# A hybrid attention and RWKV-7 layer on eight cores: adaLN sums on TensorE, compact RWKV states summed in PSUM, preparation steps one tick earlier

## The edit

In project: all eight rows of w_ada are summed on TensorE. The column c_k is spread to 32 equal columns `CB`; for each k four matmuls write four groups of 32 output partitions with 512 moving columns each, summed over k in one PSUM bank. ScalarE copies the bank, TensorE turns it by four transposes, and `AM`, `BM` are read from there. Six places instead of five; the slot 0 weights are loaded after row 3, the constants with the identity after row 5. All x blocks are normed by VectorE, all low parts made by VectorE, and of the modulations ScalarE takes the odd k.

In scan: the steps, and the duos of pairs 2 and 3, come one and two ticks earlier. `blocks_turned` follows the pair's third step in its own tick (before, it stood first in the next one, the same place in VectorE's order), `inverses_turned` ends the tick ahead of the pair's first duo. Only the two 64x64 diagonal parts of A are made, and ScalarE copies them, scaled with `keep`. B is no longer made by itself: `pass_on` sums it, and A times the last state, in PSUM. All seven states of a pair are kept, each 128x64; the flags `snap` and `back` are multiplied into the own r (`RES`), and `apply_state` sums over the seven.

```diff
-        ADA = 5
+        in_left = 6
                 for k in range(KD):
-                    if k >= ADA and k - ADA in ROWS_BY_PE:
-                        sp.wait_ge(p_ada, ROWS_BY_PE.index(k - ADA) + 1)
-                    elif k >= ADA:
-                        sp.wait_ge(d_acc, 2 * ROWS_BY_DVE.index(k - ADA) + 2)
+                    if k >= in_left:
+                        sp.wait_ge(p_ada, k - in_left + 1)
...
+                    if k == 3:
+                        sp.dma_start(WR[:, 0], w_slots[0]).then_inc(s_w[0], 16)
+                    if k == 5:
+                        sp.dma_start(CST[:, :], consts[:, 0:KEPT]).then_inc(s_ident, 16)
...
+                act.wait_ge(p_ada, KD)
+                act.activation(MODS, PS[:, 6, :], ACT.Copy).then_inc(a_mods, 1)
+                act.wait_ge(d_mod, 2)
+                modulate(1)
+                for k in range(0, KD, 2):
+                    h_high(k)
+                    if k + 3 < KD:
+                        modulate(k + 3)
+                    h_high(k + 1)
...
+                dve.wait_ge(a_rs, 1)
+                dve.reciprocal(RSTD[:, :], RSTD[:, :]).then_inc(d_rs, 1)
                 dve.wait_ge(d_rs, 1)
-                for k in NORMED_BY_DVE:
+                for k in range(KD):
+                    dve.wait_ge(s_x[k], 16)
                     dve.tensor_tensor(X[:, k], X[:, k], RSTD[:, :], ALU.mult).then_inc(d_xn, 1)
...
+                groups = [slice(32 * j, 32 * j + 32) for j in range(4)]
+                pe.wait_ge(d_cb, 1)
+                for k in range(KD):
+                    pe.wait_ge(s_ada[k], 16)
+                    for j, rows in enumerate(groups):
+                        m = pe.matmul(PS[rows, 6, :], CB[:, k], WA[k][:, j * HALF:(j + 1) * HALF], start=(k == 0), stop=(k == KD - 1))
                     m.then_inc(p_ada, 1)
+                pe.wait_ge(a_mods, 1)
+                pe.wait_ge(s_ident, 16)
+                for j in range(4):
+                    m = pe.transpose(PS[:, 7, j * P:(j + 1) * P], MODS[:, j * P:(j + 1) * P], cst("ident"))
                 m.then_inc(p_mod, 1)
...
-BEGIN = [t0 + 2 * j for t0 in (0, 10, 22, 32) for j in range(NDUO)]
-STEPS_AT = {7: 6, 9: 7, 13: 8, 17: 9, 19: 10, 23: 11}
-FIRST_STEP, FIRST_RATES_AT = 6, 5
-SUBSTITUTE_AT = {1: (0, 9), 2: (14, 21), 3: (24, 31)}
+BEGIN = [t0 + 2 * j for t0 in (0, 10, 20, 30) for j in range(NDUO)]
+STEPS_AT = {6: 6, 8: 7, 12: 8, 16: 9, 18: 10, 22: 11}
+FIRST_STEP, FIRST_RATES_AT = 6, 4
...
+                        if stage == 5 and not own(d):
+                            e = maps(d)
+                            act.wait_ge(p_tb[u], sum(not own(x) for x in range(u, d + 1, RING)))
+                            if e >= 4:
+                                act.wait_ge(p_ch, chain_count(e - 4))
+                            for c, pos in enumerate(chunks_of(d)):
+                                act.activation(TB[:, e % 4, c], PS[:, bank(d), c * HD:(c + 1) * HD], ACT.Copy, scale=g["prm"]("keep", pos)).then_inc(a_tb, 1)
...
+                            dve.tensor_tensor(RES[:, 0:OTHERS], RE[:, 0].unsqueeze(1).broadcast_to((P, OTHERS, CH)),
+                                              g["prms"]("snap", 0, OTHERS).unsqueeze(2).broadcast_to((P, OTHERS, CH)), ALU.mult)
+                            dve.tensor_scalar(RES[:, OTHERS], RE[:, 1], g["prm"]("back"), None, ALU.mult).then_inc(d_res, 1)
...
-                            dve.scalar_tensor_tensor(out=ST[:, :], in0=S[:, :], scalar=EM2[:, p, pos:pos + 1], in1=B, op0=ALU.mult, op1=ALU.add).then_inc(d_st, 1)
...
-                            dve.scalar_tensor_tensor(out=S[:, :], in0=PS[:, 7, 0:P], scalar=g["prm"]("keep", pos), in1=ST[:, :], op0=ALU.mult, op1=ALU.add).then_inc(d_s, 1)
...
-                            dve.scalar_tensor_tensor(out=SF[:, :], in0=S[:, :], scalar=g["prm"]("snap", pos), in1=SF[:, :], op0=ALU.mult, op1=ALU.add).then_inc(d_sf, 1)
+                            dve.scalar_tensor_tensor(out=S[:, pos], in0=S[:, pos - 1], scalar=EM2[:, p, pos:pos + 1], in1=mapped,
+                                                     op0=ALU.mult, op1=ALU.add).then_inc(d_s, 1)
...
-                        pe.matmul(o[:, 0:P], wu[:, 0:P], TOK[:, p % 2, pos, 0], start=True, stop=True)
-                        pe.matmul(o[:, P:2 * P], TOK[:, p % 2, pos, 0], wu[:, P:2 * P], start=True, stop=False)
-                        last = pe.matmul(o[:, P:2 * P], TOK[:, p % 2, pos, 1], VT[:, pos, p, :], start=False, stop=True)
+                        for h in range(2):
+                            last = pe.matmul(PS[halves(h), bank(d), c * HD:(c + 1) * HD], solved(d)[:, (4 * c + h) * HD:(4 * c + h + 1) * HD],
+                                             m["TOK"][p % 3][:, pos, 0, halves(h)], start=True, stop=True)
...
+                    for h in range(2):
+                        last = pe.matmul(mapped[halves(h)], tok[:, pos, 0, halves(h)], solved(d)[:, (4 * c + 2 + h) * HD:(4 * c + 3 + h) * HD], start=True, stop=False)
+                    for h in range(2):
+                        last = pe.matmul(mapped[halves(h)], tok[:, pos, 1, halves(h)], VT[:, pos, p, halves(h)], start=False, stop=(pos == 0))
                     if pos:
-                        pe.matmul(PS[:, 7, 0:P], TB[:, e % 2, 2 * c * P:(2 * c + 1) * P], S[:, :], start=True, stop=True).then_inc(p_ch, 1)
+                        pe.wait_ge(a_tb, n + 1)
+                        for h in range(2):
+                            last = pe.matmul(mapped[halves(h)], TB[halves(h), e % 4, c], S[halves(h), pos - 1], start=False, stop=True)
+                    last.then_inc(p_ch, 1)
...
-                    for z, state in enumerate((SF, SBK)):
-                        last = pe.matmul(PS[:, 7, (2 + z) * P:(3 + z) * P], state[:, :], RE[:, z], start=True, stop=True)
+                    for pos in range(OTHERS):
+                        for h in range(2):
+                            pe.matmul(PS[halves(h), 7, 2 * P:3 * P], S[halves(h), pos], RES[halves(h), pos], start=(pos == 0), stop=(pos == OTHERS - 1))
+                    for h in range(2):
+                        last = pe.matmul(PS[halves(h), 7, 3 * P:4 * P], S[halves(h), OTHERS - 1], RES[halves(h), OTHERS], start=True, stop=True)
                     last.then_inc(p_ap, 1)
```

More of the change, by code:

```diff
@@ L154, in project @@
         AM, BM = sb("AM", [P, KD]), sb("BM", [P, KD])
[L156 to L159 removed]
+        in_left = 6
+        WA = [LEFT[:, k % in_left * 2 * D:(k % in_left + 1) * 2 * D] for k in range(KD)]
+        own_h = HO[:, :, :].rearrange("p a b -> p (a b)")
+        SQX = [LEFT[:, in_left * 2 * D:in_left * 2 * D + XW], own_h]
+        CB = LEFT[:, in_left * 2 * D + XW:][:, 0:KD * 32].rearrange("p (k n) -> p k n", k=KD)
+        MODS = own_h[:, 0:HALF]
         flat = X[:, :, :].rearrange("p a b -> p (a b)")
@@ L188, in project @@
             "own_copied", "r_left_tap", "r_shifted", "q_squares", "qk_normed", "times_cos", "times_sin", "roped"))
-        ROWS_BY_PE = (1, 3)
-        ROWS_BY_DVE = tuple(k for k in range(KD) if k not in ROWS_BY_PE)
-        p_ada, d_sum = sem("ada_rows_by_pe"), sem("mod_added")
-        NORMED_BY_POOL, NORMED_BY_DVE = (0, 1, 2, 3, 5, 7), (4, 6)
+        H_BY_ACT, H_BY_DVE = (1, 3, 5, 7), (0, 2, 4, 6)
         slot_banks = lambda n: 3 * (n % 2)
@@ L339, in high, with modulate, h_high @@
                     act.activation(WH[:, n % 2], WR[:, n % WRING], ACT.Copy).then_inc(a_wh, 1)
-                high(0)
-                for k in range(KD):
+                def modulate(k):
+                    act.wait_ge(d_xn, k + 1)
+                    act.activation(X[:, k], X[:, k], ACT.Identity, scale=AM[:, k:k + 1], bias=BM[:, k:k + 1]).then_inc(a_h, 1)
+                def h_high(k):
                     act.wait_ge(d_h, k + 1)
                     act.activation(HH[:, k], X[:, k], ACT.Copy).then_inc(a_hh, 1)
+                high(0)
+                act.wait_ge(p_ada, KD)
[7 more added lines that the diff above has]
+                    h_high(k + 1)
                 act.activation(HO[:, :, :], X[:, :, XW - HALO:XW], ACT.Copy).then_inc(a_ho, 1)
@@ L519, in _ @@
-                for n in range(1, len(ROWS_BY_PE) + 1):
-                    dve.wait_ge(d_sum, n)
-                    for to, first in ((AM, KD), (BM, 0)):
-                        last = dve.tensor_tensor(to[:, :], PS[:, 6, 2 * KD * n + first:2 * KD * n + first + KD], to[:, :], ALU.add)
-                    last.then_inc(d_sum, 1)
-                dve.wait_ge(d_sum, len(ROWS_BY_PE) + 1)
+                turned_mods = PS[:, 7, :].rearrange("p (b g r) -> p g b r", b=4, g=4)[:, :, :, 0]
+                by_group = lambda a: a.rearrange("p (g b) -> p g b", g=2)
@@ L762, in rest @@
         m["GSUM"], by_pair = pair(m["RH"], 1)[:, 0:D], PAIRS * CH
-        m["YS"], m["YQ"], m["RIN"] = (pair(m["TOK"], 1)[:, u * by_pair:(u + 1) * by_pair] for u in range(3))
+        m["YS"], m["YQ"], m["RIN"] = (pair(TOK, 0)[:, u * by_pair:(u + 1) * by_pair] for u in range(3))
```

(21 more changed lines are left out.)

174 lines of the change are left out of this document (78 added, 96 removed).

## The computation

```python
c_act = silu(c)
shift, scale, gate = split(c_act @ w_ada + b_ada)            # w_ada: 1024 x 3072
h = rms_norm(x, g_pre) * (1 + scale) + shift                 # x: 1024 tokens x 1024
q, k, v, g_att, rwkv_in, g_rwkv = split(h @ w_in)
y_att = axial_gqa_attention(q, k, v)
r, kr, vr, wd, ad = split(centered_shift(rwkv_in, taps))
# RWKV-7, per head of 64 channels, forwards and backwards over the tokens, summed:
#   S = S * w_t - (S kk_t) akk_t^T + v_t k_t^T ;   y_t = S r_t
out = concat(y_att * silu(g_att), y_rwkv * silu(g_rwkv)) @ w_out
x = x + gate * rms_norm(out, g_post)
```

## Where the time went without the edit

| what | us |
|---|---|
| median of 3 runs (lowest, highest) | 649.66 (648.72, 651.85) |
| the profiled execution, its own time | 649.83 |
| its span, core 6, the slowest of 8 (641.8 to 648.1) | 648.1 |
| TensorE, share of the span busy | 516.1, 80% |
| VectorE | 409.3, 63% |
| GpSimd | 246.7, 38% |
| ScalarE | 199.7, 31% |
| DMA, bytes | 50.83 MB, mean 78 GB/s |

### Its profile

One profiled execution on the slowest core, in us unless ns is written; L12 is line 12 of the kernel. 1 busy time (PEld: TensorE's weight loads), 2 busy tenths in 40 slices (PEclk: granted clock), 3 DMA queues, 4 the chain that ended last, 5 costly groups with the idle time before them and its releaser, 6 DMA issues. The chain is left out here.

```text
span 648.1 us, 10119 instructions; the slowest of 8 cores (641.8 to 648.1 us)
## 1 busy us (share of the span) xinstructions
PE 516.1 (80%) x4058; PEld 432.7 (67%) x4058; DVE 409.3 (63%) x682; ACT 199.7 (31%) x419; POOL 246.7 (38%) x304
## 2 busy tenths in 40 slices
PE   4942679999999989689877868879897599159975
PEld 2642669999999978456545657768786488148832
DVE  0498753548476238577577654997879955065746
ACT  3400255333333224356314412344324232002120
POOL 0095365446544010000289338820089518810000
PEclk9855699999999999899678958898999789669979
DMA  8994111352352375210000020000000000005360
GB/s 232 332 315 135 33 47 52 85 185 97 108 169 66 123 231 189 73 50 25 1 0 1 1 74 2 26 26 25 1 3 1 0 2 3 0 1 163 100 129 33
DMA packets 15119, 50.83 MB, mean 78 GB/s; under 512 B 1504, under 2 KB 4960, under 8 KB 14048
## 3 DMA queue, kind: packets, MB, share of 16 engines
q1 hardware_dynamic: 15072, 50.18, 25.6%
HBM read 44.41 MB, written 5.77 MB: 77 GB/s over the span
## 5 line engine op out<-in xcount | busy, mean ns | idle before, releaser
L659 PE MATMUL PS<-HH,SPLIT 128*128 128x390 f32 x528 | 105.6, 330 | 10.6 <-DVE HL L545 8.3
L659 PEld LDWEIGHTS PS<-HH,SPLIT 128*128 128x128 f32 x528 | 87.3, 192 | 14.4 <-issue 9.2
L1038 POOL TENSOR_TENSOR XS<-XS,TMP 128x31 f32<-128x31 f32 (+15 forms) x124 | 73.2, 591 | 9.7
L1036 POOL TENSOR_TENSOR TMP<-NT,XS 128x31 f32<-128x31 f32 (+15 forms) x124 | 69.6, 561 | 9.7
L659 PE MATMUL PS<-HL,SPLIT 128*128 128x390 f32 (+1 forms) x264 | 57.5, 326 | 0.0
L1031 POOL MEMSET XS<- 128x1024 f32 x4 | 3.8, 952 | 138.3 <-DVE NT L1014 118.3
L1374 DVE TENSOR_TENSOR PLACE<-PS,RH 128x512 f32<-128x512 f32 (+1 forms) x60 | 37.2, 635 | 28.5 <-PE PS L1458 27.1
L553 DVE SCALAR_TENSOR_TENSOR X<-PS,PRM,X 128x128 f32<-128x128 f32 x72 | 19.4, 343 | 53.1 <-ACT X L355 53.1
L1458 PE MATMUL PS<-PLACE 128*128 128x128 f32 x288 | 44.9, 301 | 6.0 <-DVE PLACE L1374 6.0
L1467 PE MATMUL PS<-PLACE,INV 32*32 32x128 f32 x576 | 21.6, 288 | 31.2 <-DVE PLACE L1374 31.0
L1458 PEld LDWEIGHTS PS<-PLACE 128*128 128x128 f32 x288 | 38.5, 206 | 11.6 <-DVE PLACE L1374 8.1
(11 more groups left out here) (240 smaller groups left out, 1146.8 us busy)
## 6 DMA issues: line engine op xcount, KB each, us to landing
WR<-in_w_slots SPq DMA_DIRECT2D x27, 512.0 KB, 5.3
LEFT<-in_w_ada SPq DMA_DIRECT2D x8, 1024.0 KB, 17.8
keys<-X SPq DMA_DIRECT2D x8, 576.0 KB, 4.6
KR<-keys SPq DMA_DIRECT2D x12, 384.0 KB, 3.9
X<-in_xt SPq DMA_DIRECT2D x8, 520.0 KB, 10.7
RSTD<-in_w_ada SPq DMA_DIRECT2D x4, 512.0 KB, 4.3
LEFT<-in_w_ada SPq DMA_DIRECT2D x4, 512.0 KB, 4.6
CS<-in_consts SPq DMA_DIRECT2D x2, 512.0 KB, 11.9
```

Source lines behind the costliest of these rows:

```text
L659: m = pe.matmul(PS[:, slot_banks(n) + b, 0:hi - lo], w[:, n % 2, k, :], h[:, k, lo:hi], start=(k == 0 and term == 0), stop=(k == KD - 1 an ...
L1036: link(pool.tensor_tensor(t, NT[:, j + 1:32, j].unsqueeze(2).broadcast_to((P, low, left)), XS[:, j, 0:left].unsqueeze(1).broadcast_to((P, ...
L1038: step = pool.tensor_tensor(XS[:, j + 1:32, 0:left], XS[:, j + 1:32, 0:left], t, ALU.add)
```

## Timing with the edit

Change in run time: -2.7%.

| kernel | median us (lowest to highest) | ratio to before, 95% interval |
|---|---|---|
| before, same chip | 650.75 (648.72 to 653.19) | |
| changed | 632.90 (630.58 to 635.83) | 0.9726, 0.967 to 0.9783 |

Predicted 626 us, in a range of 612 to 638. The changed kernel gains 17.8 us and not 23.8. The profiled execution took 633.62 us, its span 631.7 on core 4, whose rows follow.

What follows compares the result with a forecast made beforehand. VectorE's sums of w_ada were taken to bound project, and GpSimd's last substitution, then a full TensorE, to bound scan. 649.8 - 20.9 - 6.0 + 3.5 = 626.4, predicted 626 us, range 612 to 638.

Steps and rivals of the forecast that it cites:

- (c): Scan: small instructions at 0.10 us, form changes at 0.27, substitutions no earlier; scan +6 instead of -2.5, 635 us; 13%.
- Part 1: Project: row sums leave VectorE for TensorE, factors at 52.1, slot 1 starts at 72.1 instead of 93.04; -20.9 us.
- the second waiter: Project: GpSimd's low part for slot 1, behind ScalarE's copies, predicted ready at 70.6 us.
- (a): Project: the four 32-wide groups don't overlap, but TensorE has the full clock; project +3.7, 630 us; 10%.
- (b): Project: groups run one after another at clock 0.50, slot 1 starts at 105; +12, total 659 us; 4%.
- Part 2: Scan up to pair 3's inverses: earlier rates and lighter VectorE work until GpSimd bounds; -6.0 us for all that follows.
- the prediction's own sign: Scan: the forecast counts as wrong if pair 3's inverses come over 10 us or under 2 us earlier.
- VectorE's relief of 2.9 us: Scan before pair 2's blocks are turned: some 8.4 us less VectorE work, a third counted; -2.9 us.
- The rates' 3.1 us: Scan's start: the first step's rates on TensorE move a tick forward, from 397.63 to 394.53; -3.1 us.
- Part 3: Scan after the inverses: earlier begin of pair 3 against colder clock, form changes, applying states and RES; +3.5 us.
- the larger reading: Scan after the inverses: each form change costs a matmul's whole lead, 0.27 instead of 0.10 us; sum 3 us higher.
- (d): Scan saves more: VectorE's 8.4 us count in full and the tail stays at -2; 615 us; 9%.

Runs made afterwards that it cites:

- e9: Changed kernel with the old ticks of the steps and first rates put back, begins of pairs 2 and 3 left two ticks earlier; 638.97 us, ratio 0.9848.
- e3: Changed kernel with the old ticks for steps, first rates, begins and fetches, compact states kept; 630.14 us, ratio 0.9659.
- e8: Kernel before with only the new project, plus first rates at tick 4 in place of 5; 629.80 us, ratio 0.9702.
- e10: e3 with the steps and first rates moved to the changed kernel's earlier ticks, begins and fetches left as before; 628.49 us, ratio 0.969.
- e11: e3 with pair 3's last step at tick 21, not 23, and pair 2's inverses fetched at 21, not 20; 619.55 us, ratio 0.9544.
- e6: Changed kernel with RES and its state matmuls made for only one of the seven forward states; 626.3 us, ratio 0.9647.
- e5: Changed kernel with the states of before, summed by VectorE alone, three token buffer sets kept; 633.20 us, ratio 0.9759.

## Afterwards

### Why the prediction came out as it did

The time is inside the range, 6.9 us above 626, and just outside the 619 to 632 that the prediction gives its own mechanism. The sum got there with errors of both signs, and part of that is luck: scan was missed by 7.2 us, project by 2.2 the other way, and the range had been drawn wide enough to take in rival (c).

**Part 1, project: -23.1, predicted -20.9.** The mechanism was right up to the factors: TensorE idle between rows, the DMA last, factors at 50.96 (52.1). The row of w_ada takes 1.93 us at the low clock (I took 1.5), under the DMA's time for one. The step that was mis-sized is "TensorE needs 15.00/8 = 1.87 us a block": 15.00 was the length of my window in the earlier trace rows, not of a slot. A slot is 72 matmuls, and by the window's own 93 in 15.00 us that is 11.6 us, 1.45 a block. From the first matmul to slot 1 it took 14.1 us, where I had 16.5; the clock was at 0.50 for the first 3 us and averaged 0.80 over the next 3, after a stretch in which TensorE had worked 3.05 of 8.00 us. What released slot 1 in the end was the second waiter, which I had ready 1.5 us ahead of TensorE: GpSimd's low part of the weights, which ended at 68.68, with TensorE idle for the last 0.47 us. Rivals (a) and (b) are out: one after another, eight instructions would take 3.44 us at the full clock and 6.88 at half, and they took 1.93 at 0.50.

**Part 2, up to pair 3's inverses: +2.0 at I3, predicted -6.0.** This is the step that failed. Its words: "the order of steps and duos is the same with one plain tick's duo work less", and "VectorE now has less to do in that stretch, so GpSimd bounds it". The first is true of the lists up to B2, for pair 2's blocks, and false for pair 3's: with the begins two ticks earlier and the steps one, more duo work stands in front of the last step, not less (e9). The second is true with the old ticks (e3: I2 0.1 us after GpSimd's end) and false with the new ones (3.6 us after). By the prediction's own sign, inverses of pair 3 under 2 us earlier, this part is wrong: they came 2.0 us later. The single terms were fine where they stood alone. VectorE's relief of 2.9 us is e3's 2.7 at B2. The rates' 3.1 us came as 3.3, but more than that is given back before step 6's scores when its tick doesn't move along (e8). Together they should have put B2 at 78.9; it came at 81.3.

The Trainium skill, SBUF — State Buffer, "SBUF: two separate sides", has a rule that a VectorE instruction with two inputs in SBUF and a GpSimd instruction that reads SBUF shut each other out. The traces agree with it. Pair 3's substitution takes 38.9 to 39.0 us where a `RES` product falls beside it (the changed kernel, e10, e11), and 38.2 to 38.3 us where the product falls ahead of it (e3, e9) or most of it is left out (e6). That is 0.7 us a product, near the 1 us of the prediction. VectorE pays too: the `RES` product took 1.48 us beside GpSimd in e11 and 1.16 us in the changed kernel (at 513.38), but 1.09 us in e3, where GpSimd was idle.

**Part 3, after the inverses: +2.3, predicted +3.5.** One tick less between the inverses and pair 3's begin: -3.0 with the old states (46.0 to 43.0), -2.1 with the compact ones; -2.7 was predicted. `RES` and apply: 5.4 predicted, 4.8 measured for six sevenths of them (e6). All else, with the form changes: +0.8 by my terms, +0.6 measured (e6 against e5). By the larger reading of the Trainium skill's rule, in TensorEngine Tiling (Array Packing), Key Properties, that a mode change drains TensorE, the sum would have been 3 us higher; the 0.6 does not leave room for that.

**Rivals.** (c), scan returns more than it saves, is what happened: +4.7, predicted for it +6 at 13%. Its mechanism, small instructions at 0.10 us and substitutions following on each other, is not: the loss comes with the new order (236.9 against 245.0 with the old states, 238.7 against 241.5 with the compact ones). I had priced the sizes of the parts with care and the order, which decides, with one sentence. (d) is out. The 6.9 us above the forecast are scan's 7.2 (+4.7 in place of -2.5), less project's 2.2, with 0.9 more between slot 1 and scan's start (287.3 to 288.2) and about 1 us by which these runs lie higher as a whole, before too (650.75 in place of 649.66).

**What stays open.** Why both tick moves together, with the compact states, cost only 2.8 us in scan when the begins with their fetches cost 12.4 and the steps alone 1.5. Of the begins' 12.4, 5.4 fall before B2, where the fetch at tick 9 is all that differs; the rest I have not taken apart. Nor does the count of what is queued explain e10: up to the fetch in tick 20 its queues hold the same work as e3's, in another order, and it gets there 8.0 us later. How much of this is the granted clock is open too.
